# The opening of a two-block kernel by channel tiles: shift and scale per tile, and three first units with the contraction outside

## The chip, the cores and the metric

One core of a Trainium2 chip runs one program. The metric is the device time of one execution in microseconds (us); of the kernel before three runs are known. TensorE is PE in the profile (PEld is its weight load), VectorE is DVE, ScalarE is ACT, GpSimd is POOL and SyncE, which issues most of the loads, is SP.

## The reference

Two transformer-like blocks run one after the other on x of 512 x 1024 in fp32. The part that matters is the start of the first block:

```python
mod = (jax.nn.silu(c) @ w_ada[i] + b_ada[i])[:, None, :]
shift_m, scale_m, gate_m, shift_f, scale_f, gate_f = jnp.split(mod, N_MOD, axis=-1)
h = rmsnorm(x, norm_mix_w[i]) * (1.0 + scale_m) + shift_m
x = x + gate_m * hybrid_mixer(h, w_in[i], ...)
```

`hybrid_mixer` multiplies h by `w_in`. Of the product, one part (dt, 32 columns) gives the time steps of a state-space scan, one part (x, B, C) goes through a causal convolution over four time steps and a silu, and one part (z) is a gate. The scan runs in chunks of 128 tokens, for four groups of heads. The rest of the first block and the whole second block (mLSTM, windowed attention, feed-forward) follow.

## The kernel before

x lies transposed in SBUF: 128 channels on the partitions, 8 channel tiles k, 512 tokens along the free dimension. Every weight is loaded in units of up to 128 x 2048 numbers (`load_unit`, SP), and every product is made from three matmuls: a weight is split into a high part in fp32r (`split_hi`, ACT) and a low part (`split_lo`, POOL: raw minus high, in pieces of 128 x 512), and the activations likewise into `h_hi` and `h_lo`. PE runs a unit tile by tile: for each tile all eight k, and for each k high by high, low activations by high weights, and high by low weights (`project`, L857 and L853). `main` are four PSUM banks for units, `aux` A to D four banks for everything else; `bank_use` gives their uses in order.

The order is written out by hand. A unit has `mid` and `end` steps: PE runs them behind the first and the second half of the unit's matmuls, ACT, DVE and POOL run their own part of them, each engine in the order of its program. The first units are DT (32 columns), X0 and X1 (256 columns each), BC (256), Z0 and Z1 (one matrix in two halves of the contraction). Their steps: `dt_turn` and `dt_gates` (mid of X0) make the time steps; `dt_sums` (mid of X1) their sums along a chunk; `seg_rows` (end of X1) and `seg_fill` (mid of BC, on POOL, four multiplications of 64 x 1024) make the operands of the decay, which PE needs in `ssd_scores` (end of Z0, L1065 and L1066); `xs_turn` (g, t) transposes the t-th tile of x of group g.

A tile of X0, X1 or BC is convolved by ACT and DVE together (`convolve`): ACT scales it into `tmp` (L1324), DVE adds three shifted products (L1840), ACT takes the tanh (L1336), and DVE multiplies (L1865) when the next convolution begins (`finish_silu`). `tmp` has two slots for this, so a convolution that comes two after another waits until PE has transposed the earlier one (`read_by_pe(turn_of[cn - 2], 0)`). ACT splits the weights of the unit after next at the start of a unit, that is at X1 for BC, at BC for Z0 and at Z0 for Z1, in front of that unit's own convolutions. POOL does the same with its low parts, in front of that unit's `mid` steps.

The opening ahead of DT: SP loads the parameters, the constants, x in one piece, and then `w_ada`'s scale columns and shift columns, eight pieces of 128 x 1024 each (`ada_first`), with at most four of them under way. DVE sums each set over the contraction by eight passes of 128 x 1024 (`add_piece`, L2006 and L2008), PE sums over the partitions (`ada_sum`, L1010). The norm's squares are made by ACT (L1465) and summed by PE (L1002); the root and the reciprocal are taken on 128 x 512 (L1474, L2046). Then, for each k, DVE multiplies x by scale and root (L2071), ACT adds the shift for the high part (L1482), and DVE makes the low part (L2076); DT's matmuls follow k by k.

## Time and profile before

| | us |
|---|---|
| median of three runs (lowest to highest) | 1754.83 (1752.57 to 1756.19) |
| the profiled execution | 1754.44 |
| its span in the trace | 1752.3 |
| PE busy | 1661.3 (95% of the span) |
| DVE busy | 868.2 (50%) |
| POOL busy | 807.0 (46%) |
| ACT busy | 652.1 (37%) |

Busy time is the sum of an engine's instructions. PE's instructions overlap one another by design, so its share says that it seldom waits, not how much of its peak is used. Times in a list of instructions count from the start of the span; 2.1 us of the profiled execution lie outside of the span. The granted clock is given as a share of the full clock of TensorE: 1.00 is 2.4 GHz, 0.50 is 1.2 GHz.

### The profile page before, as it was taken

Reading aid. Unit: us, or ns where it says so; the run is one execution under the profiler, and the core shown is the slowest. Engines: PE = TensorE matmul, PEld = TensorE weight load, DVE = VectorE, ACT = ScalarE, POOL = GpSimd, SP = SyncE. Lnnn points to the kernel's source line nnn. Section 1 sums busy time; section 2 is a strip of 40 time slices with the busy share of each in tenths; the row PEclk is TensorE's granted clock in tenths of the full one; section 3 lists DMA queues with packets and bytes.
Section 4 is the critical chain, followed back from the end, with each engine's and each line's share of the span. In section 5 each row is a group of like instructions: output and inputs, shape, how many; then the busy total and the mean of one; then the engine's idle time right before and its main releaser. Section 6 shows DMA issues by size and latency. Waiting matters only on the chain.

```text
span 1752.3 us, 21948 instructions
## 1 busy us (share of the span) xinstructions
PE 1661.3 (95%) x8074; PEld 1373.7 (78%) x8074; DVE 868.2 (50%) x1222; ACT 652.1 (37%) x1019; POOL 807.0 (46%) x666
## 2 busy tenths in 40 slices
PE   2898999999999999999999999989879999999997
PEld 1676878787878888888888889778758888888886
DVE  5546554555385445643335434586575754113324
ACT  3444434343323322542124323355225543334431
POOL 1274555546445545454454454232334555444444
PEclk8899999999999999999999999999989999999999
DMA  8120222112225445244545542221102143232221
GB/s 333 45 76 29 93 73 74 72 72 97 73 72 212 167 147 198 99 163 167 180 163 189 192 156 87 74 73 49 49 24 72 51 166 106 85 111 97 90 99 64
DMA packets 36392, 194.40 MB, mean 111 GB/s; under 512 B 4032, under 2 KB 6336, under 8 KB 20928
## 3 DMA queue, kind: packets, MB, share of 16 engines
q1 hardware_dynamic: 24768, 151.06, 24.0%
q10 hardware_dynamic: 11520, 41.95, 7.0%
q8 instruction: 65, 1.06, 0.2%
q14 instruction: 39, 0.32, 0.1%
HBM read 190.90 MB, written 2.10 MB: 110 GB/s over the span
## 4 chain that ended last, share of the span: by engine, by line
PE 83%; DVE 10%; ACT 2%; issue 2%; DMA 1%; POOL 0%; SPq 0%; DVEq 0%; ACTq 0%; POOLq 0%
PE main L857 63%; PE main L853 8%; PE main L850 2%; PE auxB L1010 1%; PE auxD L1089 1%; PE main L916 1%; DVE tmp L2390 1%; DMA ada_first<-w_ada 1%; PE auxD L1154 1%; DVE tmp L1840 1%; DVE ysum L2096 1%; PE auxC L1082 1%; PE auxB L1076 1%; DVE ada_first L2008 1%; ACT w_hi L1303 0%
## 5 line engine op out<-in xcount | busy, mean ns | idle before, releaser
L666 POOL TENSOR_TENSOR w_lo<-raw,w_hi 128x512 fp32r<-128x512 f32 (+1 forms) x522 | 693.6, 1361 | 747.4 <-ACT w_hi L1303 743.6
L857 PE MATMUL main<-h_hi,w_hi 128*128 128x512 f32 (+1 forms) x1088 | 429.9, 395 | 5.5 <-ACT h_hi L1482 4.8
L857 PE MATMUL main<-h_lo,w_hi 128*128 128x512 f32 (+1 forms) x1088 | 425.8, 391 | 0.0
L857 PE MATMUL main<-h_hi,w_lo 128*128 128x512 f32 (+1 forms) x1088 | 425.8, 391 | 0.0
L1303 ACT ACTIVATE w_hi<-raw 128x1024 fp32r<-128x1024 f32 (+2 forms) x268 | 258.1, 1011 | 243.7 <-PE main L857 180.0
L857 PEld LDWEIGHTS main<-h_hi,w_hi 128*128 128x128 f32 (+1 forms) x1088 | 204.4, 188 | 53.4 <-issue 7.2
L857 PEld LDWEIGHTS main<-h_hi,w_lo 128*128 128x128 f32 (+1 forms) x1088 | 204.2, 188 | 45.5 <-issue 0.8
L857 PEld LDWEIGHTS main<-h_lo,w_hi 128*128 128x128 f32 (+1 forms) x1088 | 204.3, 188 | 42.2 <-issue 0.2
L1983 DVE SCALAR_TENSOR_TENSOR tmp<-main,par,tmp 128x511 f32<-128x511 f32 x88 | 65.9, 749 | 165.5 <-ACT tmp L1415 164.0
L2008 DVE SCALAR_TENSOR_TENSOR ada_acc<-ada_raw,cs,ada_acc 128x1024 f32<-128x1024 f32 x70 | 106.7, 1524 | 35.1 <-DMA ada_raw<-w_ada 26.1
L1840 DVE SCALAR_TENSOR_TENSOR tmp<-main,half,tmp 128x511 f32<-128x511 f32 (+2 forms) x96 | 71.8, 748 | 44.2 <-ACT tmp L1324 41.8
L853 PE MATMUL main<-w_hi,h_hi 128*128 128x512 f32 x224 | 90.5, 404 | 0.0
L853 PE MATMUL main<-w_lo,h_hi 128*128 128x512 f32 x224 | 88.8, 396 | 0.0
L853 PE MATMUL main<-w_hi,h_lo 128*128 128x512 f32 x224 | 88.5, 395 | 0.0
L857 PE MATMUL main<-f_hi,w_hi 128*128 128x512 f32 x224 | 87.5, 391 | 0.0
L857 PE MATMUL main<-f_hi,w_lo 128*128 128x512 f32 x224 | 87.2, 389 | 0.0
L857 PE MATMUL main<-f_lo,w_hi 128*128 128x512 f32 x224 | 87.2, 389 | 0.0
L1934 DVE TENSOR_TENSOR tmp<-tmp 128x512 f32<-128x512 f32 x32 | 34.8, 1087 | 79.4 <-ACT f_hi L1385 79.1
L857 PE MATMUL main<-g_hi,w_hi 128*128 128x512 f32 x154 | 59.9, 389 | 0.0
L857 PE MATMUL main<-g_lo,w_hi 128*128 128x512 f32 x154 | 59.9, 389 | 0.0
L857 PE MATMUL main<-g_hi,w_lo 128*128 128x512 f32 x154 | 59.9, 389 | 0.0
L1381 ACT ACTIVATE tmp<-main 128x512 f32<-128x512 f32 x32 | 19.1, 598 | 94.7 <-PE main L857 92.7
(468 smaller groups left out, 2717.6 us busy)
## 6 DMA issues: line engine op xcount, KB each, us to landing
raw<-stream SPq DMA_DIRECT2D x118, 1024.0 KB, 4.8
ada_raw<-w_ada ACTq DMA_DIRECT2D x80, 512.0 KB, 4.6
ada_first<-w_ada SPq DMA_DIRECT2D x16, 512.0 KB, 6.9
raw<-stream SPq DMA_DIRECT2D x8, 768.0 KB, 4.2
raw<-stream SPq DMA_DIRECT2D x8, 640.0 KB, 3.9
x<-x_in SPq DMA_DIRECT2D x2, 2048.0 KB, 9.8
out<-x SPq DMA_DIRECT2D x16, 128.0 KB, 1.8
con<-consts SPq DMA_DIRECT2D x1, 486.0 KB, 4.0
```

What stands on the lines that cost most here:

```text
L666: nc.gpsimd.tensor_tensor(w_lo[:, s, a:b], raw[:, s, a:b], w_hi[:, s, a:b], ALU.subtract).then_inc(lo_done, 1)
L850: ins = nc.tensor.matmul(bank[:, 0:SEQ // 2], w[:, k, chunk(t % 2)], a[:, ka_, half_cols[t // 2]], start=start, stop=stop)
L853: ins = nc.tensor.matmul(bank[:, 0:u.cols], a[:, ka_, chunk(t)], w[:, k, :], start=start, stop=stop)
L857: ins = nc.tensor.matmul(bank[0:n, :], w[:, k, col:col + n], a[:, ka_, :], start=start, stop=stop)
L916: ins = nc.tensor.matmul(bank[:, half_cols[h]], w[:, k, chunk(t)], a[:, k, half_cols[h]], start=start, stop=stop)
L1010: ins = nc.tensor.matmul(bank[:, t:t + 1], acc[:, chunk(t)], ones[:, 0:1], start=True, stop=True)
L1303: run_act(w_hi[:, s, a:b], raw[:, s, a:b], ACT.Copy).then_inc(hi_done, 1)
L1381: link(run_act(tmp[:, n % 2, :], bank[:, :], ACT.Relu))
L1840: ins = stt(acc[:, d:SEQ], bank[:, 0:SEQ - d], w[:, 3 - d:4 - d], acc[:, d:SEQ], ALU.mult, ALU.add)
L1934: link(tt(tmp[:, 2 + n % 2, :], tmp[:, n % 2, :], tmp[:, n % 2, :], ALU.mult))
L1983: link(stt(acc[:, d:SEQ], bank[:, 0:SEQ - d], wt, acc[:, d:SEQ], ALU.mult, ALU.add))
L2008: link(stt(acc, src, c, acc, ALU.mult, ALU.add))
```

## The change

The opening is turned by 90 degrees. `w_ada`'s shift and scale columns are packed so that one load brings the 128 shift columns and the 128 scale columns of one channel tile, for all of the contraction (units AD, 128 x 2048 each). DVE sums such a tile in eight passes of 128 x 256 (`ada_of_tile`), PE sums it over the partitions (`ada_columns`), and DVE makes the tile's product at once (`first_product`). From the third tile on, the sums of tile k + 1 stand ahead of the product of tile k. ACT makes the high part and a biased copy, POOL makes the low part from both (`first_low`).

The norm's squares are added on DVE, the root and the reciprocal are taken on 128 x 4, and PE spreads the result over a bank. x is loaded in four pieces.

DT, X0 and X1 are multiplied together with the contraction outside: for each k, first the three tiles of DT and X0, then (one k behind) the two of X1. DT's product lies in `aux` A, its weights in `yt_lo`. The low parts of X0 and X1 are made on POOL between those of h. The steps of group 0 are moved: `xs_turn` (0, 0) and (0, 1) to the middle of BC, (0, 2) and (0, 3) to its end, `dt_sums` to the middle of BC, `seg_rows` and `seg_fill` to the middle of Z0. The constant part of `seg_first` and `seg_last` is copied by ACT between the high parts of h.

```diff
+    u += [Unit("AD", "w_ada", 0, KD, [(P * k, P, 0), (D_MODEL + P * k, P, 0)], "h", tag=k) for k in range(KD)]
...
-    before[0] += all_sums(0) + [("norm", 0)]
     mid[find("X0")] += [("dt_turn", 0), ("dt_gates", 0)]
-    mid[find("X1")] += [("dt_sums", 0)]
-    end[find("X1")] += [("seg_rows", 0)]
-    mid[find("BC")] += [("seg_fill", 0)]
+    mid[find("BC")] += [("dt_sums", 0)]
+    mid[find("Z0")] += [("seg_rows", 0), ("seg_fill", 0)]
     for g in range(GROUPS):
         for t in range(4):
-            slot(2 * find("X1", g) + t).append(("xs_turn", (g, t)))
+            if g:
+                slot(2 * find("X1", g) + t).append(("xs_turn", (g, t)))
+            else:
+                slot(2 * find("BC") + (0, 0, 1, 1)[t]).append(("xs_turn", (g, t)))
         end[find("BC", g)] += [("silu", g)]
         mid[find("Z0", g)] += [("b_turn", g)]
...
-            "att_join": "A", "cross": "CADB", "sum3": "D"}
+            "att_join": "A", "cross": "CADB", "sum3": "D", "norm0": "CD"}
...
-            banks = "DB"[item[1] % 2]
-        elif name == "sumsq":
-            banks = "D" if item == (0, 0) else ""
+            banks = "DB"[item[1] % 2] if item[0] else "DBCA"[item[1]]
+        elif name == "ad":
+            banks = "BC"[item % 2]
...
+
+        def weights(u):
+
+            k = u.kn * u.cols
+            return dt_weights if u.n == 0 else (w_hi[:, u.n % 2, 0:k], w_lo[:, u.n % 2, 0:k])
+
+        def first_slot(k):
...
-            sp.dma_start(x[:, :, :], x_in).then_inc(x_in_sem, 16)
-            AHEAD = 4
-            for s in (1, 0):
-                load_unit(units[1 - s])
-                for k in range(KD):
-
-                    i = KD * (1 - s) + k - AHEAD
-                    if i >= 0:
-                        sp.wait_ge(first_in[i % KD], 16 * (i // KD + 1))
-                    sp.dma_start(ada_first[:, KD * s + k, :],
-                                 w_ada[P * k:P * (k + 1), ADA_COLS * s:ADA_COLS * (s + 1)]).then_inc(first_in[k], 16)
+            for q in range(4):
+                sp.dma_start(x[:, 2 * q:2 * q + 2, :], x_in[:, 2 * q:2 * q + 2, :]).then_inc(x_first[q], 16)
+            load_unit(units[0])
+            for u in ada_units:
+                if u.tag in (1, 2):
+                    load_unit(units[u.tag])
+                sp.dma_start(ada_first[:, u.tag, :, :].rearrange("p q c -> p (q c)"), stream[u.n, :, :]).then_inc(first_in[u.tag], 16)
             for u in units:
                 if u.name == "OUT" and u.tag == 2:
 
                     sp.wait_ge(mx_lo, KD)
                     sp.dma_start(x[:, :, :], x_in).then_inc(x_back, 16)
-                if u.n >= 2:
+                if u.n >= 3:
                     load_unit(u)
             for h in range(2):
                 for k in OUT_ORDER:
...
+            split_lo(units[1], 0, 2)
+            first_low(0)
+            split_lo(units[1], 2, 2)
+            split_lo(units[2], 0, 1)
+            first_low(1)
+            split_lo(units[2], 1, 1)
+            first_low(2)
+            split_lo(units[2], 2, 1)
+            first_low(3)
+            split_lo(units[2], 3, 1)
+            for k in range(4, KD):
+                first_low(k)
             for u in units:
                 run(before[u.n])
                 if u.n - 1 in crossing and u.name == "FU":
                     cross5()
                 elif u.n - 1 in crossing:
                     odd_lows(crossing[u.n - 1])
-                if u.n + 1 < len(units):
+                if 1 < u.n < len(units) - 1:
                     split_lo(units[u.n + 1])
                 run(sorted(mid[u.n], key=xdt_first))
                 run(sorted(end[u.n], key=xdt_first))
...
-                    return
-                if item == sum_stage(i):
-                    bank, full = take(("sumsq", item), 0)
-                for k in range(2 * pair, 2 * pair + 2):
-                    pe.wait_ge(norm_sq, KD * i + k + 1)
-                    ins = nc.tensor.matmul(aux["D"][:, :], ones, tmp[:, k % 2, :], start=(k == 0), stop=(k == KD - 1))
-                    ins.then_inc(norm_use if k < KD - 1 else aux_full["D"], 1)
+            def first_units():
+
...
+                def tiles_of(ns, k):
+
+                    jobs = []
+                    for n in ns:
+                        u = units[n]
+                        wh, wl = (w.rearrange("p (k c) -> p k c", k=KD) for w in weights(u))
+                        for t in range(u.n_tiles):
+                            rows = min(P, u.cols)
+                            bank = aux["A"] if n == 0 else main[(u.job0 + t) % 4]
+                            jobs.append((u, t, bank[0:rows, :], wh[:, k, P * t:P * t + rows], wl[:, k, P * t:P * t + rows]))
+                    for n in ns:
+                        pe.wait_ge(hi_done, high_parts(units[n], (k + 1) * units[n].cols))
+                    pe.wait_ge(norm_hi, k + 1)
+                    for u, t, to, wh, wl in jobs:
+                        nc.tensor.matmul(to, wh, h_hi[:, k, :], start=(k == 0), stop=False)
+                    for n in ns:
+                        pe.wait_ge(lo_done, low_pieces(units[n], k))
+                    for u, t, to, wh, wl in jobs:
+                        nc.tensor.matmul(to, wl, h_hi[:, k, :], start=False, stop=False)
+                    pe.wait_ge(norm_lo, k + 1)
+                    for u, t, to, wh, wl in jobs:
+                        ins = nc.tensor.matmul(to, wh, h_lo[:, k, :], start=False, stop=(k == KD - 1))
+                        if k == KD - 1:
+                            ins.then_inc(main_full[(u.job0 + t) % 4], 1)
+
+                for _ in range(16):
+                    nc.tensor.matmul(main[1][:, 0:P], ident, ident, start=True, stop=True)
+                bank, full = take(("norm0", 0), 0)
+                pe.wait_ge(add_first, KD - 1)
+                for c in range(TC):
+                    ins = nc.tensor.matmul(bank[:, chunk(c)], rstd[:, chunk(c)], ones, start=True, stop=True)
+                ins.then_inc(full, 1)
+                bank, full = take(("norm0", 0), 1)
+                pe.wait_ge(inv_first, 1)
+                for c in range(TC):
+                    ins = nc.tensor.matmul(bank[:, chunk(c)], r_col[:, c:c + 1].to_broadcast([P, P]), ident, start=True, stop=True)
+                ins.then_inc(full, 1)
+                for _ in range(8):
+                    nc.tensor.matmul(main[1][:, 0:P], ident, ident, start=True, stop=True)
+                ada_columns(0)
+                tiles_of((0, 1), 0)
+                ada_columns(1)
+                tiles_of((0, 1), 1)
+                ada_columns(2)
+                tiles_of((2,), 0)
+                for k in range(2, KD):
+                    if k + 1 < KD:
+                        ada_columns(k + 1)
+                    tiles_of((0, 1), k)
+                    tiles_of((2,), k - 1)
+                tiles_of((2,), KD - 1)
 
             def ada_sum(s, n):
                 bank, full = take(("ada_sum", s), 0)
-                pe.wait_ge(ada_ready, s + 1 if s > 1 else 2 - s)
-                acc = ada_acc if s > 1 else ada_first[:, KD * s, :]
+                pe.wait_ge(ada_ready, s - 1)
                 for t in range(KD):
-                    ins = nc.tensor.matmul(bank[:, t:t + 1], acc[:, chunk(t)], ones[:, 0:1], start=True, stop=True)
+                    ins = nc.tensor.matmul(bank[:, t:t + 1], ada_acc[:, chunk(t)], ones[:, 0:1], start=True, stop=True)
                 ins.then_inc(full, 1)
 
...
-                    run(before[u.n])
+                run(before[u.n])
+                if u.n < 3:
+                    run(mid[u.n])
...
@@ -1446,40 +1520,53 @@
...
-                        act.wait_ge(norm_tmp, KD * m + k + 1)
-                        run_act(h_hi[:, k, :], tmp[:, 2 + k % 2, :], ACT.Identity, bias=shift[:, k:k + 1]).then_inc(norm_hi, 1)
+
+            def first_norm():
+
+                def high(k):
+                    act.wait_ge(norm_tmp, k + 1)
+                    run_act(h_hi[:, k, :], first_slot(k), ACT.Identity, bias=mod_at(0)[:, k:k + 1]).then_inc(norm_hi, 1)
+                    run_act(first_slot(k), first_slot(k), ACT.Identity, bias=mod_at(0)[:, k:k + 1]).then_inc(id_first, 1)
+
+                act.wait_ge(both_in, 1)
+                run_act(weight_both, weight_both, ACT.Sqrt, bias=pc("eps2"))
+                for k in range(KD):
+                    act.wait_ge(x_first[k // 2], 16)
+                    if k >= 3:
+                        act.wait_ge(add_first, k - 2)
+                    run_act(tmp[:, k % 2, :] if k else rstd[:, :], x[:, k, :], ACT.Square).then_inc(norm_sq, 1)
+                split_hi(units[0])
+                bank, free = full(("norm0", 0), 0)
+                link(run_act(root, bank[:, :].rearrange("p (c t) -> p c t", c=TC)[:, :, 0], ACT.Sqrt, bias=NORM_EPS_OF[0],
+                             scale=1.0 / D_MODEL))
+                act.sem_inc(free, 1)
+                act.sem_inc(norm_rt, 1)
+                split_hi(units[1])
+                high(0)
+                split_hi(units[2])
+                for k in range(1, KD):
+                    high(k)
+                    if k < TC + 1:
+                        ins = run_act(seg_rhs[k - 1][2 * HEADS:P, :, :], over64(cc("slot_of")[2 * HEADS:P, :], P), ACT.Copy)
+                        if k == TC:
+                            ins.then_inc(seg_set, 1)
 
             def root_half_of(i, h, b):
...
             for u in units:
-                run(before[u.n] if u.n else before[0][KD // 2:])
-                if 0 < u.n < len(units) - 1 and u.n - 1 not in crossing:
+                run(before[u.n])
+                if 1 < u.n < len(units) - 1 and u.n - 1 not in crossing:
                     split_hi(units[u.n + 1])
                 if u.n in crossing:
                     if u.name == "WO":
...
                     convolve(u, t)
                 elif u.name == "DT":
-                    bank, free = tile(j)
-                    link(nc.vector.tensor_copy(sq_out[0:HEADS, :], bank[0:HEADS, :]))
...
                 else:
-                    link(stt(acc, src, c, acc, ALU.mult, ALU.add))
+                    link(stt(ada_acc[:, :], src, c, ada_acc[:, :], ALU.mult, ALU.add))
+
+            def ada_of_tile(k):
+
+                acc = ada_first[:, k, 0, :]
+                dve.wait_ge(first_in[k], 16)
+                link(ts(acc, acc, cs[:, 0, 0:1], None, ALU.mult))
+                for q in range(1, KD):
+                    link(stt(acc, ada_first[:, k, q, :], cs[:, 0, q:q + 1], acc, ALU.mult, ALU.add))
+                dve.sem_inc(ad_acc, 1)
+
+            def first_product(k):
+
+                bank, free = full(("ad", k), 0)
+                spread, spread_free = full(("norm0", 0), 1)
+                tt(mod_at(0)[:, k:k + 1], bank[:, 0:1], pc("b_ada", k, k + 1), ALU.add)
+                link(stt(mul[:, 0, k:k + 1], bank[:, P:P + 1], mod_at(1)[:, k:k + 1], pc("norm_mix", k, k + 1), ALU.add, ALU.mult))
+                dve.sem_inc(free, 1)
+                if k >= 4:
+                    dve.wait_ge(norm_lo, k - 3)
+                ins = stt(first_slot(k), x[:, k, :], mul[:, 0, k:k + 1], spread[:, :], ALU.mult, ALU.mult)
+                if k == KD - 1:
+                    link(ins)
+                    dve.sem_inc(spread_free, 1)
+                    dve.sem_inc(norm_tmp, 1)
+                else:
+                    ins.then_inc(norm_tmp, 1)
+
+            def first_norm():
+
+                for k in range(1, KD):
+                    dve.wait_ge(norm_sq, k + 1)
+                    link(tt(rstd[:, :], rstd[:, :], tmp[:, k % 2, :], ALU.add))
+                    dve.sem_inc(add_first, 1)
+                dve.wait_ge(norm_rt, 1)
+                nc.vector.reciprocal(r_col, root).then_inc(inv_first, 1)
+                for k in range(2):
+                    ada_of_tile(k)
...
                 run(before[u.n])
                 if u.n in crossing:

```

## Rows read from the trace of the kernel before

**Rows 1.** The page: the chain that ended last, its shares of the span by engine.

```profile
PE 83%; DVE 10%; ACT 2%; issue 2%; DMA 1%; POOL 0%; SPq 0%; DVEq 0%; ACTq 0%; POOLq 0%
```

**Rows 2.** List of instructions of the opening: start us, us, engine, line, operation [idle before].

```profile
11.96 1.15 ACT L1465 ACTIVATE tmp<-x 128x512 f32<-128x512 f32 x2 [2.46 <-DMA x<-x_in]
34.86 9.21 DVE L2008 SCALAR_TENSOR_TENSOR ada_first<-ada_first,cs 128x1024 f32<-128x1024 f32 x7
48.11 0.17 DVE L2023 TENSOR_TENSOR mod<-auxB,par 128x8 f32<-128x8 f32 x1 [3.40 <-PE auxB L1010]
48.52 1.41 DVE L2071 SCALAR_TENSOR_TENSOR tmp<-x,mul,rstd 128x512 f32<-128x512 f32 x2 [0.24 <-DVE mod L2023]
```

**Rows 3.** Stretches: us, busy us (instructions) by engine, granted clock, DMA share, GB/s.

```profile
0.00:20.00 20.00, 7.27 (x12) 2.76 (x12) 6.57 (x16) 9.50 (x14) 0.29 (x5) 1.00 0.89 323
```

**Rows 4.** DVE's groups by line and shape: xcount | busy us, mean ns | idle before.

```profile
L2252 DVE SCALAR_TENSOR_TENSOR h_lo<-tmp,mod,h_hi 128x256 fp32r<-128x256 f32 x8 | 3.9, 490 | 0.9 <-ACT h_hi L1581 0.5 <-DVE rstd L2223 0.4
L2071 DVE SCALAR_TENSOR_TENSOR tmp<-x,mul,rstd 128x512 f32<-128x512 f32 x8 | 5.9, 751 | 0.5 <-DVE mod L2023 0.2
L2041 DVE TENSOR_TENSOR rstd<-rstd,tmp 128x512 f32<-128x512 f32 x22 | 21.2, 962 | 18.7 <-ACT tmp L1465 16.4 <-DVE x L1926 0.2 <-DVE x L1940 0.2
```

**Rows 5.** List of instructions around a later norm's root (columns as in rows 2).

```profile
708.84 0.42 DVE L2223 TENSOR_TENSOR rstd<-rstd,tmp 128x256 f32<-128x256 f32 x1 [0.64 <-ACT tmp L1571]
710.49 0.17 DVE L2229 RECIPROCAL small<-small 128x2 f32<-128x2 f32 x1 [1.22 <-ACT small L1577]
```

**Rows 6.** List of ACT's instructions behind the opening.

```profile
66.84 0.78 ACT L1324 ACTIVATE tmp<-main,half 128x512 f32<-128x512 f32 x1 [3.39 <-PE main L857]
77.50 1.99 ACT L1303 ACTIVATE w_hi<-raw 128x1024 fp32r<-128x1024 f32 x2
83.90 0.28 ACT L1615 ACTIVATE cdec<-auxA 128x128 f32<-128x128 f32 x1 [0.19 <-ACT xs_tok L1637]
85.15 0.30 ACT L1618 ACTIVATE edec<-edec 128x128 f32<-128x128 f32 x1
86.50 0.78 ACT L1324 ACTIVATE tmp<-main,half 128x512 f32<-128x512 f32 x1 [1.05 <-PE auxB L1042]
90.27 0.58 ACT L1637 ACTIVATE xs_tok<-auxB 128x512 f32<-128x512 f32 x1
91.04 0.60 ACT L1622 ACTIVATE yt_hi<-auxA 128x512 fp32r<-128x512 f32 x1 [0.20 <-ACT xs_tok L1637]
```

**Rows 7.** Lists of DVE's and POOL's instructions around 1124 us.

```profile
1121.04 0.29 DVE L1963 TENSOR_TENSOR hm<-tmp 128x128 f32<-128x128 f32 x1
1123.76 1.28 DVE L1963 TENSOR_TENSOR hm<-tmp 128x128 f32<-128x128 f32 x1
...
1123.59 5.19 POOL L666 TENSOR_TENSOR w_lo<-raw,w_hi 128x512 fp32r<-128x512 f32 x4 [10.69 <-ACT w_hi L1303]
```

**Rows 8.** PE: lists of its instructions and, last, the chain in order of time.

```profile
106.16 0.63 PE L1050 MATMUL auxA<-con,bc 128*128 128x128 f32 x4 [1.68 <-DVE bc L1865]
112.24 0.47 PE L1065 MATMUL auxB<-future_r,ident_r 128*128 128x512 f32 x1
...
133.40 5.46 PE main L857 x24
```

**Rows 9.** List of POOL's instructions behind the opening.

```profile
78.68 5.21 POOL L666 TENSOR_TENSOR w_lo<-raw,w_hi 128x512 fp32r<-128x512 f32 x4 [11.02 <-ACT w_hi L1303]
101.31 6.46 POOL L672 TENSOR_TENSOR seg_first<-yt_hi,con 64x1024 fp32r<-64x1024 f32 x3
107.84 1.89 POOL L672 TENSOR_TENSOR seg_last<-yt_hi,con 64x1024 fp32r<-64x1024 f32 x1
```

**Rows 10.** Stretches of an idle and a restarting PE (columns as in rows 3).

```profile
27.60:44.00 16.40, 0.00 (x0) 0.00 (x0) 13.03 (x9) 2.91 (x4) 4.82 (x4) 0.50 0.80 311
...
50.90:54.60 3.70, 3.69 (x8) 1.05 (x9) 3.63 (x6) 1.51 (x3) 0.00 (x0) 0.50 0.01 2
54.60:60.90 6.30, 4.30 (x16) 1.25 (x15) 5.56 (x8) 2.82 (x4) 0.00 (x0) 0.99 0.00 0
```

More of the change, by code:

```diff
@@ L318, in build @@
 def build(nc, stream, w_ada, w_ada2, x_in, params_in, consts_in, out):
-    units = plan_units()
+    units = [u for u in plan_units() if u.name != "AD"]
+    ada_units = [u for u in plan_units() if u.name == "AD"]
     before, mid, end, last, order = plan_steps(units)
     bank_use, used = {}, {b: 0 for b in "ABCD"}
-    for stage in before[0][:4] + [("ada_sum", 1), ("ada_sum", 0)] + [s for s in order if s not in before[0][:4]]:
+    for stage in [("norm0", 0)] + [("ad", k) for k in range(KD)] + order:
         bank_use[stage] = []
```

160 lines of the change are left out of this document (59 added, 101 removed).

## The prediction

> **What bounds the kernel now.** I read the page first, then the opening in stretches, then each engine's list of instructions up to 115 us. The chain that ended last is 83% PE [rows 1]: behind the opening the kernel is matmuls in a row, so what the opening gains or loses arrives at the end unless a later wait swallows it. The chain of the opening is DMA and DVE. DVE sums `w_ada` in long passes, seven of 128x1024 in 9.21 us, 1.32 each, and the first product follows at 48.52 [rows 2]. DT then trails product by product, and X0's first tile is taken over by ACT at 66.84 [rows 6]. I call that moment T0; it comes again after the change, so I work out two things: when T0 comes, and how long it is from T0 to the first scan matmul `L1065`, which before starts at 112.24 [rows 8]. Behind `L1065` the program is the same.
>
> **The change: when T0 comes.** The loads aren't what binds. Ahead of the first tile's megabyte lie 3.1 MB (parameters, constants, x, DT's weights); 4.1 MB at 323 GB/s [rows 3] from 2 us on land by 15. Further tiles need 3.2 us each, every second one at first with a unit's weights beside it: 6.5.
>
> The norm: ACT squares from 11.96 at about 0.6 each [rows 2], with x in quarters it starts earlier and has two squares left when the last quarter lands: 13.2. The last add, 0.96 [rows 4], gives 14.2. From an add to the inverse root of the same kind of sum it took 1.40 (708.84 + 0.42 to 710.49 + 0.17 [rows 5]), so DVE can begin on tile 0 at 15.6; its spread matmuls hide behind that tile.
>
> A tile is eight DVE passes of 128x256, each waiting for the one before. The nearest row is a pass of that size at 490 ns; I take 0.52 with the wait between linked passes (from the long passes' 1.32 less 768 columns at 1.02 ns, the difference of the 512- and 256-column rows, it would be 0.53 [rows 2, 4]). Eight are 4.16. (The first of a tile is a cheaper kind; that could save 1 us over all tiles.) The two column operations and the product: 48.11 to 48.52, then 0.75 [rows 2, 4], 1.15 together. That is 5.31 a tile and 42.5 for eight, where 16 long passes at 1.32 are at most 21.1 for the same sums. For the first two tiles nothing is looked ahead, so DVE also waits for PE's column sums, 0.7 each (two matmuls and the way there and back): 1.4. The last product would end at 15.6 + 42.5 + 1.4 = 59.5.
>
> This leaves out POOL, which did little in the opening before. Now it makes the low parts of X0 and X1 (8 subtractions of 128x512) and the eight low parts of h while DVE sums tiles. What this costs is in the trace: a 128x128 DVE operation that reads two SBUF tensors takes 0.29 alone and 1.28 as soon as POOL's subtractions run; POOL's four take 5.19, no more than the 5.21 elsewhere [rows 7, 9]. The short one pays, 1.0 for each POOL subtraction. Following POOL's written order, 13 of the 16 fall into a tile's sums (one in tile 0, four in tile 1, two each in 2, 4 and 5, one each in 6 and 7; the others meet a product, whose second input lies in PSUM, or come after the last). 13 us; bounds: 0 if 128x256 passes escape it, 16 if each waits for a whole subtraction of 1.25. I take 13, by the row of short passes, since these are short too. Last product: 72.5.
>
> The tail: from the product before the last, ACT makes high part and biased copy (0.78 each by its nearest row [rows 6]), POOL the low (1.3 [rows 9]), then PE has 18 matmuls in its written order before X0 is done, at 5.46/24 = 0.2275 [rows 8] 4.1 us: 6.95, of which 1.15 lie before the last product's end. T0 = 72.5 + 5.8 = 78.3, 11.5 later than before; but X1 is done 2.7 later, at 81, where before it was done at about 86 (the turn behind it releases ACT at 86.50 [rows 6]).
>
> There is a rule that speaks against this part. The Trainium skill, "SBUF — State Buffer", section "Who interferes with whom", says that a DVE instruction with two SBUF inputs and a GpSimd instruction that reads SBUF exclude each other, and that the second to issue blocks until the first is done. By it each of the 13 would cost up to a whole subtraction, 16 us, and the time would be 3 us above my sum; the row above shows 1.0 and decides.
>
> **The change: from T0 to the scan.** Before, DT, X0 and X1 ran one after the other on PE, and the convolutions of one unit ran under the matmuls of the next. Now both units are full at nearly the same moment, and in the order written behind them the engines wait for one another in turn. ACT splits BC's weights only at unit X1, after both convolutions of X0. X1's convolutions reuse X0's `tmp`, and ACT and DVE so wait for `xs_turn` (0,0), which PE has been given behind the first half of BC. BC's convolutions in turn wait for (0,2) at BC's end. `seg_fill` now stands behind Z1's low parts on POOL. Added up from T0:
> - X0's two convolutions with `dt_gates` between them, to ACT's split for BC: 77.50 - 66.84 = 10.7 [rows 6].
> - split, first low piece: 1.2 + 1.3 = 2.5 [rows 6, 9]: 13.2. PE has been idle for 8 us.
> - the other 22 matmuls of BC's first half: 5.0, plus 0.9 because PE starts at the lower clock: 19.1. A turn and its way to ACT: 0.7. 19.8.
> - X1's two convolutions, 90.27 - 86.50 = 3.8 each [rows 6]: 27.4. ACT's split for Z0, 2.0: 29.4. BC's first convolution: 33.2.
> - two copies of turns (0.77 each, 90.27 to the next at 91.04), `dt_sums` on ACT and DVE 85.45 - 83.90 = 1.55 [rows 6]: 36.3.
> - BC's second convolution, with the multiply that is left of the first, 4.2: 40.5. Two more copies, 1.5: 42.0.
> - ACT's split for Z1 to POOL's start 1.2, POOL's four subtractions 5.2 [rows 9]: 48.4.
> - `seg_fill`: 101.31 + 6.46 + 1.9, with its memset, 8.6 [rows 9]: 57.0.
>
> PE gets Z0's second half done at about T0 + 50 and then waits. So `L1065` starts at 78.3 + 57.0 = 135.3, 23.1 later than before, though three units' matmuls were done earlier than X1's end before. In the kernel before the same things stood in PE's shadow: PE's one wait in that stretch was 1.68 [rows 8].
>
> PE enters the scan after some 7 us of waiting. After idle time the granted clock was 0.50, the lower level, and it stayed there for the first 3.7 us of matmuls [rows 10], half of which, 1.8, is lost again. Sum: 23.1 + 1.8 = 24.9, and 1754.44 of the profiled execution (0.39 below the median of its three runs) becomes 1779.3. Nothing further hides it: the stretch behind is the same chain of PE, DVE and ACT, started later. Costed at nothing: the moved constant copies on ACT (in its idle time between two products), 24 short matmuls to keep PE going, the removed matmuls of the squares (PE was waiting there), and the loads, which move past nothing that was due: SP's one new wait, for DT's low part, ends while two megabytes are still under way.
>
> **The rivals.**
> *Faster: the matmuls set the pace behind the units.* If ACT and DVE kept up, only PE's work would lie between X1's end and `L1065`: BC and Z0 10.9 each, turns and sums 4.9, 26.7 in all. From T0 = 78.3 that gives 107.7, 4.5 earlier than before, 1749.9; from 65.3 (no contention) 94.7, 1736.9. The point from which it decides: T0 to `L1065` under 33.9. The written order speaks against it, five convolutions of 3.8 in a row are 19 alone. For it: I may have read a wait too strictly.
> *No contention.* T0 = 65.3, `L1065` at 122.3, 1754.4 + 10.1 + 1.8 = 1766.3. For it: the rows of contention are of other passes than these.
> *The opening's matmuls all run at the lower clock.* Each tile's 15 matmuls are followed by a wait. The last 18 would cost 3.4 more and X1's 12 behind them hold `dt_turn` up by 2.3: 1782.7 to 1785. Against it: DT's matmuls, in bursts with waits, kept a granted clock of 0.99 once it was up [rows 10]. The Trainium skill, "TensorE: Matmul & The Clock Gate", section "HAM oscillation — how this bites in real kernels", tells of a kernel whose short bursts between waits for operands each start slow; by that this rival is what happens.
> *The change doesn't take effect as said.* If the units weren't done behind the tiles but after them, X0 and X1 would end 10 us later still: over 1785.
>
> **How the numbers follow.** Forecast 0.55, no contention 0.18, lower clock 0.12, faster 0.10, the rest (not as said, or a later wait swallowing most) 0.05. Forecast, no contention and lower clock hold 0.85; with the cheaper first pass, the 16 us of full blocking, and up to 4 us of later waits that may shrink, they reach from 1760 to 1787. 0.2% is 3.5 us, about what a measurement of this kernel can tell from no change. Faster by more: 0.10; within: 0.04 (no contention and a swallowed part); slower: 0.86.
>
> **What would show it.** DVE's 128x256 passes at 0.48 alone and about 1.5 under POOL; the last first product near 72 (60 without contention); ACT's identity for X0 near 78; PE idle for 8 us ahead of BC and for 7 ahead of `L1065`, there waiting for POOL's `seg_last`; `L1065` near 135. It is wrong if ACT's convolutions of X1 start before BC's first half is through, if `seg_fill` is done before Z0's matmuls, or if a later wait (PE's ahead of the first `ssd_turn`) shrinks by more than half.

## The result, and the profile after

The changed kernel takes 1783.8 us (median of four runs, 1782.2 to 1785.8), the kernel before, run beside it, 1753.7; the ratio is 1.0172, 95% interval 1.0160 to 1.0184. The forecast was 1779.3. The two profiled executions took 1754.44 and 1783.51 us, 29.1 apart where 24.9 had been forecast.

| profiled execution, us | before | forecast | after |
|---|---|---|---|
| T0: ACT takes X0's first tile over | 66.84 | 78.3 | 78.96 |
| first scan matmul (`L1065`, now `L1137`) | 112.24 | 135.3 | 137.18 |
| from T0 to it | 45.4 | 57.0 | 58.2 |
| from it to the end of the execution | 1642.2 | 1644.0 | 1646.3 |

The page's chain of work that ended last, against rows 1: PE's share is 3 points lower, and DMA, 1% before, is no longer in it.

```profile
PE 80%; DVE 9%; ACT 2%; issue 2%; POOL 0%; DVEq 0%; ACTq 0%; POOLq 0%
```

DVE's list in the opening (start, duration, line, shape, count). Seven passes of a tile alone take 3.61, 0.516 each; with two POOL subtractions among them 5.41, with four 7.18. There are 64 short passes in place of 16 of 1.32 [rows 2]. The last product ends at 73.11.

```profile
16.62 5.38 DVE L2097 SCALAR_TENSOR_TENSOR ada_first<-ada_first,cs 128x256 f32<-128x256 f32 x7
...
24.35 7.18 DVE L2097 SCALAR_TENSOR_TENSOR ada_first<-ada_first,cs 128x256 f32<-128x256 f32 x7
...
34.44 5.41 DVE L2097 SCALAR_TENSOR_TENSOR ada_first<-ada_first,cs 128x256 f32<-128x256 f32 x7
40.38 3.61 DVE L2097 SCALAR_TENSOR_TENSOR ada_first<-ada_first,cs 128x256 f32<-128x256 f32 x7
...
72.36 0.75 DVE L2109 SCALAR_TENSOR_TENSOR tmp<-x,mul,auxD 128x512 f32<-128x512 f32 x1
```

POOL's list beside it: tile 1's four subtractions are the one of 25.50 and the three of 26.98; none falls into the passes at 40.38. A subtraction takes 1.42 to 1.52 here, and 1.29 at the end of the opening, where no sums run beside it.

```profile
25.50 1.52 POOL L682 TENSOR_TENSOR h_lo<-tmp,h_hi 128x512 fp32r<-128x512 f32 x1 [3.77 <-ACT tmp L1546]
26.98 4.26 POOL L678 TENSOR_TENSOR w_lo<-raw,w_hi 128x512 fp32r<-128x512 f32 x3
35.58 1.52 POOL L682 TENSOR_TENSOR h_lo<-tmp,h_hi 128x512 fp32r<-128x512 f32 x1 [4.34 <-ACT tmp L1546]
37.06 1.46 POOL L678 TENSOR_TENSOR w_lo<-raw,w_hi 128x512 fp32r<-128x512 f32 x1
46.84 1.52 POOL L682 TENSOR_TENSOR h_lo<-tmp,h_hi 128x512 fp32r<-128x512 f32 x1 [8.31 <-ACT tmp L1546]
```

ACT behind T0 (rows 6 before): the split for BC comes 10.66 behind T0, then ACT waits 7.75 for `xs_turn` (0,0), and BC's second convolution (117.26) waits again.

```profile
78.96 0.78 ACT L1398 ACTIVATE tmp<-main,half 128x512 f32<-128x512 f32 x1 [4.34 <-PE main L1047]
...
89.62 1.99 ACT L1377 ACTIVATE w_hi<-raw 128x1024 fp32r<-128x1024 f32 x2
99.36 0.78 ACT L1398 ACTIVATE tmp<-main,half 128x512 f32<-128x512 f32 x1 [7.75 <-issue]
...
117.26 0.78 ACT L1398 ACTIVATE tmp<-main,half 128x512 f32<-128x512 f32 x1 [1.65 <-DVE bc L1947]
...
122.67 2.01 ACT L1377 ACTIVATE w_hi<-raw 128x1024 fp32r<-128x1024 f32 x2 [0.27 <-ACT xs_tok L1724]
```

PE's list in the same stretch, its waits. Before, its one wait of over 1 us between T0 and the scan was 1.68 [rows 8]; now they are 8.55 for BC's weights, 8.97 ahead of `xs_turn` (0,3), and 4.76 ahead of the scan. The last has no releaser in the list; POOL's list shows `seg_last` ending at 137.03.

```profile
90.81 0.76 PE L880 MATMUL main<-h_hi,w_hi 128*128 128x512 f32 x1 [8.55 <-ACT w_hi L1377]
...
116.05 1.12 PE L1114 MATMUL auxA<-con,tmp 128*128 128x128 f32 x4 [8.97 <-DVEq L2405]
...
126.06 0.66 PE L1105 MATMUL auxA<-con,seg_left 128*128 128x128 f32 x4 [0.73 <-ACTq L1734]
...
137.18 0.76 PE L1137 MATMUL auxB<-future_r,ident_r 128*128 128x512 f32 x1 [4.76 <-issue]
137.74 0.63 PE L1138 MATMUL auxB<-seg_first,seg_lhs 128*128 128x512 f32 x1
...
142.38 0.39 PE L876 MATMUL main<-w_lo,h_hi 128*128 128x512 f32 x1
```

Until 142 the scan's matmuls are 0.43 apart, then 0.23; the granted clock from 137.18 to 146.18 was 0.71, and 1.00 in the same stretch before (112.24 to 118.87). Matched against the list of before, PE is 24.9 late at the scan, 27.3 late at the first state product (`L1082`, now `L1154`: 118.87 before, 146.18 now) and 28.4 late behind the next wait of 4, where 11 matmuls run at the slow pace and before 6 did. The end is 29.1 late. That wait stands ahead of the first `ssd_turn` and has hardly shrunk (the first line is of the kernel before):

```profile
150.28 1.11 PE L1098 MATMUL auxA<-con,z 128*128 128x128 f32 x4 [4.21 <-DVEq L2328]
177.59 1.12 PE L1170 MATMUL auxA<-con,z 128*128 128x128 f32 x4 [4.03 <-DVEq L2423]
```

### The profile page after: what moved, and what is told of

Same layout as the page of the kernel before. It is cut to its first block, busy times and chain, and to the rows that moved or that the text cites. A ratio compares the mean times of both kernels' runs of the same rounds, so it can differ in the third digit from the quotient of the medians.

```text
span 1781.7 us, 22137 instructions
## 1 busy us (share of the span) xinstructions
PE 1679.1 (94%) x8122; PEld 1392.2 (78%) x8122; DVE 887.8 (50%) x1283; ACT 657.6 (37%) x1027; POOL 817.3 (46%) x674
## 4 chain that ended last, share of the span: by engine, by line
PE 80%; DVE 9%; ACT 2%; issue 2%; POOL 0%; DVEq 0%; ACTq 0%; POOLq 0%
PE main L880 60%; PE main L876 8%; PE main L873 2%; PE auxD L1161 1%; PE main L939 1%; PE auxB L1082 1%; DVE tmp L1922 1%; PE auxD L1226 1%; DVE ysum L2191 1%; ACT w_hi L1377 1%; PE auxC L1154 1%; DVE tmp L2485 1%; PE auxB L1148 0%; PE auxB L1200 0%; DVE x L2172 0%
## 5 line engine op out<-in xcount | busy, mean ns | idle before, releaser
L678 POOL TENSOR_TENSOR w_lo<-raw,w_hi 128x512 fp32r<-128x512 f32 x521 | 692.0, 1359 | 713.4 <-ACT w_hi L1377 709.9
L880 PE MATMUL main<-h_hi,w_hi 128*128 128x512 f32 (+1 forms) x1048 | 414.7, 396 | 8.6 <-ACT w_hi L1377 8.6
L880 PE MATMUL main<-h_hi,w_lo 128*128 128x512 f32 (+1 forms) x1048 | 410.7, 392 | 0.1
L880 PE MATMUL main<-h_lo,w_hi 128*128 128x512 f32 (+1 forms) x1048 | 410.4, 392 | 0.0
L880 PEld LDWEIGHTS main<-h_hi,w_hi 128*128 128x128 f32 (+1 forms) x1048 | 198.1, 189 | 51.0 <-issue 10.0
L880 PEld LDWEIGHTS main<-h_hi,w_lo 128*128 128x128 f32 (+1 forms) x1048 | 197.5, 188 | 43.6 <-POOL w_lo L678 0.9
L880 PEld LDWEIGHTS main<-h_lo,w_hi 128*128 128x128 f32 (+1 forms) x1048 | 198.1, 189 | 41.2 <-issue 0.2
```

What stands on the lines that cost most here:

```text
L678: nc.gpsimd.tensor_tensor(lo[:, a:b], raw[:, s, a:b], hi[:, a:b], ALU.subtract).then_inc(lo_done, 1)
L880: ins = nc.tensor.matmul(bank[0:n, :], w[:, k, col:col + n], a[:, ka_, :], start=start, stop=stop)
```

## The experiments

All times are in us. T0 and the scan's start are those of the profiled execution, and "rest" is its time less the scan's start; the median is that of all runs of the kernel.

| kernel | T0 | scan | T0 to scan | rest | median |
|---|---|---|---|---|---|
| before | 66.84 | 112.24 | 45.4 | 1642.2 | 1753.7 |
| after | 78.96 | 137.18 | 58.2 | 1646.3 | 1783.8 |
| zero lows | 67.73 | 126.04 | 58.3 | 1645.5 | 1771.9 |
| copied lows | 68.83 | 127.23 | 58.4 | 1646.5 | 1773.7 (one run) |
| steps back | 79.61 | 124.75 | 45.1 | 1641.8 | 1766.8 |
| other bank | 80.70 | 138.15 | 57.5 | 1644.2 | 1782.3 (one run) |
| warm | 78.71 | 137.50 | 58.8 | 1642.0 | 1781.0 |
| hybrid | 74.88 | 133.26 | 58.4 | 1647.5 | 1774.2 |
| other order | 78.32 | 118.81 | 40.5 | 1642.6 | 1762.0 |
| both | 73.86 | 113.54 | 39.7 | 1641.7 | 1753.4 |
| later X1 | 81.46 | 122.83 | 41.4 | 1642.4 | 1763.6 |
| later X1, warm | 69.32 | 110.65 | 41.3 | 1642.4 | 1758.7 |
| wide sums, 5 | 64.65 | 106.02 | 41.4 | 1643.8 | 1748.2 |
| wide sums, 6 | 66.89 | 108.21 | 41.3 | 1644.4 | 1751.7 |

**Is it POOL that lengthens DVE's passes?**

```diff
-  nc.gpsimd.tensor_tensor(lo[:, a:b], raw[:, s, a:b], hi[:, a:b], ALU.subtract)   # X0, X1; first_low alike
+  nc.gpsimd.memset(lo[:, a:b].bitcast(F32), 0.0)
```

> The changed kernel, but POOL fills the low parts of X0's and X1's weights and of the first h with zeros in place of its 16 subtractions (this part of the computation is left out), so that in the opening POOL reads nothing of SBUF. Theory (each subtraction costs DVE's 128x256 passes 0.9 us, 13 of them fall into a tile's sums): a tile's seven passes take 3.6 everywhere, the last product ends near 61 (73.1 in the changed kernel), ACT takes X0 over near 66.5 (78.96), the first scan matmul starts near 125 (137.18), and the kernel takes 1771 us. Rival (the long tiles come from waits for PE's column sums or for a slot, not from POOL): the last product stays at 71 to 73 and the time at 1782 to 1784.

1771.9, ratio to before 1.0104 (1.0087 to 1.0120). DVE's list: every tile's passes take 3.61.

```profile
17.87 3.61 DVE L2100 SCALAR_TENSOR_TENSOR ada_first<-ada_first,cs 128x256 f32<-128x256 f32 x7
...
24.60 3.61 DVE L2100 SCALAR_TENSOR_TENSOR ada_first<-ada_first,cs 128x256 f32<-128x256 f32 x7
...
61.69 0.75 DVE L2112 SCALAR_TENSOR_TENSOR tmp<-x,mul,auxD 128x512 f32<-128x512 f32 x1
```

The changed kernel's passes of all tiles sum to 41.4, these to 28.9: 12.5 for 14 subtractions (two fall into tile 0), 0.90 each. From the first of them to the end of the last product it is 11.9 less, as DVE waits 0.6 longer for PE's first sums. The order behind the opening is untouched, and T0 to the scan stays 58.3. The rival falls.

```diff
+  nc.gpsimd.tensor_copy(lo[:, a:b], raw[:, s, a:b])   # in place of the subtraction; first_low alike
```

> As the run with zeros, but POOL copies one operand (the raw weight, or the biased h) to the low part in place of the subtraction; the low parts are wrong by that, which is the part of the computation that is changed. POOL so reads one operand in SBUF instead of two. Theory A (any reading by POOL holds DVE's passes up): a tile's seven passes take 4.1 to 5.4 where two copies fall into them, the last product ends at 67 to 73 and the time is 1776 to 1784. Theory B (it takes POOL operations with two inputs): the passes take 3.6 as with zeros, the last product ends near 62 and the time is 1771 to 1773.

Neither theory as it was put. DVE's list has 4.07 for a tile with two copies and 4.53 for one with four: 0.23 lost per copy, a quarter of what a subtraction costs. The copies themselves take 0.80 to 0.87 under the passes and 0.61 after them.

```profile
16.86 4.07 DVE L2100 SCALAR_TENSOR_TENSOR ada_first<-ada_first,cs 128x256 f32<-128x256 f32 x7
...
23.26 4.53 DVE L2100 SCALAR_TENSOR_TENSOR ada_first<-ada_first,cs 128x256 f32<-128x256 f32 x7
```

A fill, which reads nothing, costs DVE nothing (0.53 each, passes 3.61); an operation that reads does cost. The Trainium skill, "SBUF — State Buffer", section "Who interferes with whom", says the same of which pairs contend: DVE with two SBUF inputs against a GpSimd instruction that reads SBUF, not one that only writes. Of the size the runs show less than a whole GpSimd instruction each: 0.90 of a subtraction of 1.3 to 1.5, and 0.23 of a copy of 0.61 to 0.87.

**Is it the moved steps that stretch T0 to the scan?**

```diff
-    mid[find("BC")] += [("dt_sums", 0)]
-    mid[find("Z0")] += [("seg_rows", 0), ("seg_fill", 0)]
+    mid[find("X1")] += [("dt_sums", 0)]
+    end[find("X1")] += [("seg_rows", 0)]
+    mid[find("BC")] += [("seg_fill", 0)]
...
-                slot(2 * find("BC") + (0, 0, 1, 1)[t]).append(("xs_turn", (g, t)))
+                slot(2 * find("X1", g) + t).append(("xs_turn", (g, t)))
```

> The changed kernel with the moved steps of group 0 put back to where they stood before: dt_sums and xs_turn (0,0) to the middle of X1, seg_rows and xs_turn (0,1) to its end, xs_turn (0,2) and seg_fill to the middle of BC, (0,3) to its end. Theory (from T0, ACT's identity for X0's first tile, to the scan the written order costs 58 us): T0 stays at 79; X1's convolutions no longer wait for half of BC, POOL has seg_fill done before Z0's matmuls end, and T0 to the first scan matmul falls to 39 to 42; that matmul starts at 118 to 121, with PE hardly waiting there, and the time is 1764 to 1767. Rival (three units that come full together are too much for ACT and DVE in any order, five convolutions of 3.8 and the splits in a row): 54 or more from T0, over 1779.

1766.8, 1.0072 (1.0057 to 1.0087). T0 to the scan is 13.1 shorter. That is 3 less than expected, because PE has no matmuls of X1 left to run between the steps and stands 5.83 ahead of BC for `seg_rows`:

```profile
87.57 1.09 PE L1112 MATMUL auxD<-con,tmp 128*128 128x128 f32 x4 [4.68 <-DVE tmp L1945]
...
98.65 1.11 PE L1103 MATMUL auxA<-con,seg_left 128*128 128x128 f32 x4 [5.83 <-DVEq L2403]
...
124.75 0.47 PE L1135 MATMUL auxB<-future_r,ident_r 128*128 128x512 f32 x1
```

PE doesn't wait ahead of the scan here. From the scan to the first state product it takes 6.6, as before, in place of the changed kernel's 9.0, and the rest is 1641.8.

**What does the shared bank cost?** `"DBCA"` becomes `"DBCD"` for group 0's `xs_turn`.

> The changed kernel, with xs_turn (0,3) in aux bank D, which (0,0) has left, in place of bank A, which dt_sums holds until DVE's last operation. Theory (PE stood behind that bank, and BC's second convolution behind PE): xs_turn (0,3) starts near 113.5 in place of 116.05, BC's second identity near 115.5 in place of 117.26, and the first scan matmul near 135.4 in place of 137.18; the time falls by about 1.8, which only the trace can tell. Rival (ACT is late for that identity anyway): it stays at 117 and the scan at 137.

T0 came 1.7 later in this execution, and the first half of BC took PE longer (8.23 from its first matmul to `xs_turn` (0,0), against 7.55: 10 matmuls at the slow pace in place of 7). Both lie ahead of what the edit changes, so the times count from X1's first convolution on ACT (99.36 in the changed kernel, 101.77 here). The turn (0,3) comes at 13.8 (16.7 in the changed kernel), BC's second convolution at 16.2 (17.9), the scan at 36.4 (37.8). In the four other kernels with the changed kernel's order, that convolution also comes at 17.9. So the bank costs 1.7 there, about what was expected, and 1.4 of it arrives at the scan. ACT no longer waits for that convolution, and the rival falls. PE's wait ahead of the turn is now for the bank that ACT empties just then. A gain of 1.4 can't be told from the time of one run.

```profile
101.77 0.78 ACT L1398 ACTIVATE tmp<-main,half 128x512 f32<-128x512 f32 x1 [8.42 <-issue]
...
117.94 0.76 ACT L1398 ACTIVATE tmp<-main,half 128x512 f32<-128x512 f32 x1
```

```profile
115.60 1.11 PE L1114 MATMUL auxD<-con,tmp 128*128 128x128 f32 x4 [6.08 <-ACTq L1726]
...
138.15 0.77 PE L1137 MATMUL auxB<-future_r,ident_r 128*128 128x512 f32 x1 [5.33 <-issue]
```

**Is the loss behind the scan's start the clock?**

```diff
+                if n == 0:
+                    spare, _ = take(("ssd_scores", i), 1)
+                    for _ in range(WARM):   # 24
+                        nc.tensor.matmul(spare[:, 0:P], ident, ident, start=True, stop=True)
```

> The changed kernel with 24 matmuls of 128x128 into a spare bank while PE waits ahead of the first scan matmul (4.76 us). Theory (what is lost behind the scan's start is the restart at half clock): the matmuls behind it run 0.23 apart in place of 0.43 from the start, the stretch from the first scan matmul to ssd_out shrinks by 2.4 us, and the time is 1780 to 1781.2; the second restart 40 us later, 1.1 us longer in the changed kernel than before, stays. Rival (the loss behind the scan's start is of another kind, or the added matmuls only push the scan back): 1783 to 1784.

1781.0, 1.0152 (1.0137 to 1.0167): 2.8 less than the changed kernel. The idle matmuls (the list counts each twice) fill the wait and push the scan back by 0.6 (58.8 from T0), but behind them the matmuls are 0.23 apart at once, and the granted clock from 137.50 to 144.12 is 1.00. From the scan to the first state product it takes 6.6 in place of 9.0. The second restart was expected to stay as it was: from `ssd_turn` to the next product with the state it takes 8.0 here, 8.6 in the changed kernel and 7.5 before.

```profile
132.22 5.52 PE L1135 MATMUL auxB<-con 128*128 128x128 f32 x48
137.50 0.47 PE L1142 MATMUL auxB<-future_r,ident_r 128*128 128x512 f32 x1
137.81 0.39 PE L1143 MATMUL auxB<-seg_first,seg_lhs 128*128 128x512 f32 x1
138.04 0.39 PE L1142 MATMUL auxC<-future_r,ident_r 128*128 128x512 f32 x1
```

**Can the opening be made shorter?** DVE sums five pieces of a tile, PE adds the other three to the column sums (`SUMMED` is 5):

```diff
-                        ins = nc.tensor.matmul(bank[:, chunk(t)], ada_first[:, k, 0, chunk(t)], ones, start=True, stop=True)
+                        for q in range(SUMMED - 1, KD):
+                            q0 = q if q >= SUMMED else 0
+                            col = cs[:, 0, q:q + 1] if q0 else ones[:, 0:1]
+                            ins = nc.tensor.matmul(bank[:, P * t:P * t + 1], ada_first[:, k, q0, chunk(t)], col, ...)
```

> The changed kernel, with DVE summing only five of a tile's eight pieces (five passes in place of eight); PE adds the other three in the column sums (four matmuls of one column for shift and for scale, the first against ones, the others against silu(c)). Theory (DVE's passes with POOL's subtractions among them set the opening's pace): a tile takes 5 to 5.5 us in place of 7.1, the last product ends near 60 (73.1), T0 is 64 to 67 (78.96), from T0 to the first scan matmul it stays 58, and the time is 1769 to 1772. Rival (PE's 15 matmuls and the column sums then set the pace, at half clock, about 10 us a tile): T0 stays over 76 and the time over 1780.

1774.2, 1.0115 (1.0100 to 1.0131): 9.6 less than the changed kernel, where 12 to 15 had been expected. The profiled execution, 1780.8, was the longest of the four (the others took 1773.0 to 1774.2), so its T0 of 74.9 may be late for this kernel. In it PE became the bound: a tile costs it 5.2 at full clock, 1.70 of that for the column sums. Its granted clock was 0.67 from 20 to 40 us and 0.74 from 40 to 60, as the rival said in part, and then, with the same sums, 1.00. The list of stretches (us, then busy us by PE, PEld, DVE, ACT, POOL, granted clock, DMA share, GB/s):

```profile
40.00:60.00 20.00, 20.00 (x96) 17.03 (x97) 13.06 (x27) 7.17 (x9) 7.36 (x5) 0.74 0.14 53
60.00:70.00 10.00, 10.00 (x62) 8.49 (x61) 4.82 (x12) 2.68 (x4) 2.78 (x2) 1.00 0.00 0
```

**Another order behind the opening** (from T0 on; the opening is the changed kernel's, and `xs_turn` (0,3) is in bank D as in the run above):

```diff
+                slot(2 * find("X1") + (0, 1, 3, 4)[t]).append(("xs_turn", (g, t)))     # and dt_sums, seg_rows, seg_fill as before
+        (mid if g else end)[find("Z0", g)] += [("b_turn", g)]
+AHEAD = {(1, 0): 3, (1, 1): 4, (3, 1): 5}   # ACT, convolve: behind the identity of (unit, tile) split_hi(units[...])
+    # PE: project(BC, 0), mid steps of X1, project(BC, 1), end steps of X1 and BC
+    # POOL: split_lo(BC) at X0, (Z0) at X1, seg_fill, then (Z1)
```

> The changed kernel's opening with another order behind it: the steps of group 0 where they stood before, but on PE those of X1's middle behind the first half of BC and those of X1's end behind BC, xs_turn (0,2) at BC's end, (0,3) in the middle of Z0, b_turn of group 0 at Z0's end; ACT splits BC, Z0 and Z1 between a convolution's identity and its tanh (X0's two and BC's second), where it waits for DVE; POOL makes their low parts at once, and seg_fill ahead of Z1's. Theory (from T0 the written order costs 58, and 45 with the steps back, in which PE still waited 5.8 for seg_rows ahead of BC and b_turn held up half of Z0): T0 79, PE starts BC near T0 + 4, the first scan matmul stands at T0 + 37 to 40, the time is 1759 to 1762. Rival (ACT's and DVE's six convolutions in a row are the bound whatever PE's order): 44 to 46 from T0, 1766 to 1768.

1762.0, 1.0049 (1.0035 to 1.0062). From T0 to the scan it is 40.5; PE starts BC 3.6 behind T0 (81.94). BC's start and the time are what the theory said, the scan comes 0.5 later, and the rival falls. What PE still waits for is a `main` bank that BC's first convolution empties (3.31 in Z0).

```profile
109.27 0.80 PE L885 MATMUL main<-w_hi,h_hi 128*128 128x512 f32 x1 [3.31 <-DVEq L1945]
...
118.81 0.48 PE L1146 MATMUL auxB<-future_r,ident_r 128*128 128x512 f32 x1
```

> Both together: five DVE passes a tile with the rest of the sum on PE, and the other order behind the opening. Theory (the two losses are in different stretches and add up): T0 64 to 67, the first scan matmul at 102 to 106 (before: 112.24), the time 1743 to 1748, below the kernel before. Rival (with T0 earlier the loads of BC and Z0, which wait for the low parts of X0 and X1, are late): BC starts over 10 us behind T0, the time is 1750 to 1756.

1753.4, ratio 1.0004 (0.9995 to 1.0012): no difference from the kernel before that could be measured. The order behind T0 did its part (39.7), T0 came at 73.9 and not at 64 to 67: PE is again full from 40 to 60, at a granted clock of 0.77. The time lies in the rival's range, but its late loads aren't the reason: BC starts 3.6 behind T0 (77.48).

X1 then leaves the opening: its matmuls run behind X0's, where PE waited for ACT, and DVE sums four pieces. The second of the two kernels also has 24 idle matmuls at the start in place of 16 and 8.

> As the run with both, but X1 is taken out of the opening: its 48 matmuls run as an ordinary unit behind X0, where PE waited for ACT, its low parts are made on POOL behind the last low part of h, and DVE sums four pieces of a tile (PE the other four). In the run with both, PE set the opening's pace: 3.4 us of matmuls and 1.7 of column sums a tile at full clock. Theory (PE's share falls to 2.05 + 2.1 a tile, DVE's to 3.2 and one or two subtractions, and X1's 10.9 us lie under ACT's 10.7 for X0's convolutions): a tile takes 4.2 to 5, T0 is 58 to 63 (74 to 75 with both), the first scan matmul stands at T0 + 40, at 98 to 103, and the time is 1739 to 1746. Rival (each tile's matmuls run at half clock between waits, or X1 behind X0 holds BC and Z0 up): over 1750.

> The same, with 24 idle matmuls of 128x128 at the start in place of 16 and none of the 8 behind the spread of the root, which stood 3.6 us in front of the first column sums. Theory (the first tile's sums then start when DVE has them): the first product comes 2 to 3 us earlier, and if PE then sets the pace all of it reaches the end: 1737 to 1744. Rival (PE then runs at half clock for longer and gives it back): no less than the run beside it.

1763.6 (1.0051, 1.0038 to 1.0064; the profiled execution, 1765.2, is the longest of five) and 1758.7 (1.0024, 1.0014 to 1.0035; its twelve runs reach from 1753.0, the profiled one, to 1763.2); both missed. The lists of stretches show PE full from 40 to 60 with a granted clock of 0.59 in the first kernel and 0.64 in the second:

```profile
40.00:60.00 20.00, 20.00 (x91) 17.74 (x90) 9.13 (x23) 7.16 (x9) 4.53 (x3) 0.59 0.00 1
40.00:60.00 20.00, 20.00 (x92) 16.70 (x92) 8.54 (x24) 6.40 (x9) 5.32 (x4) 0.64 0.00 1
```

The same stretch had 0.83 in the changed kernel, 0.74 in the hybrid. So, in the second kernel, the column sums were made 128 columns wide again, as the changed kernel has them, with five or six pieces on DVE:

```diff
-  col = cs[:, 0, q:q + 1] if q0 else ones[:, 0:1]                      # into bank[:, P * t:P * t + 1]
+  col = cs[:, 0, q:q + 1].to_broadcast([P, P]) if q0 else ones         # into bank[:, chunk(t)]
```

> As the last run, but the column sums on PE are again 128 columns wide (the column of silu(c) is repeated 128 times), and DVE sums five pieces of a tile, PE the other three. In the runs with sums of one column the granted clock stood at 0.59 to 0.67 from 20 to 60 us while PE's records filled the time; with the changed kernel's sums of 128 columns it was 0.66 and 0.83. Theory (PE's clock fell because of the sums of one column): the granted clock from 40 to 60 us is over 0.9, PE has 2.05 + 2.4 us a tile and DVE 4.6, the last product ends near 56, T0 is 59 to 62, the first scan matmul 99 to 103, the time 1741 to 1747, below the kernel before. Rival (the clock is low because PE waits a little for every tile, whatever the sums are): 0.6 to 0.7 again, T0 over 68 and the time over 1752.

> The same with six pieces on DVE and two on PE, so that DVE (5.1 us a tile) waits less for PE (2.05 + 1.8). Theory: T0 61 to 64, the time 1743 to 1749. Rival (clock low whatever the sums are): with less to do PE still keeps up, 3.85 at full clock and 7.7 at half, T0 over 70 and the time over 1752.

1748.2, ratio 0.9961 (0.9949 to 0.9974), and 1751.7, 0.9983 (0.9974 to 0.9992). The granted clock from 40 to 60 is 1.00 in both; a tile takes 4.65 with five pieces, product to product:

```profile
40.00:60.00 20.00, 17.42 (x109) 13.84 (x109) 16.87 (x35) 9.71 (x13) 6.06 (x4) 1.00 0.00 1
```

```profile
44.08 0.75 DVE L2125 SCALAR_TENSOR_TENSOR tmp<-x,mul,auxD 128x512 f32<-128x512 f32 x1
...
48.73 0.75 DVE L2125 SCALAR_TENSOR_TENSOR tmp<-x,mul,auxD 128x512 f32<-128x512 f32 x1
```

With five pieces the new opening beats both kernels, by 6 us against before and by 36 against the changed one. Both times are above what was expected, and T0 is 3 late with either (64.65 and 66.89). With five pieces DVE waits 3.93 and 3.62 for the column sums of the first two tiles, which PE runs at a granted clock of 0.75 (20 to 40 us). That the width of the sums is what raised the clock isn't shown: DVE also makes one pass a tile more than in the kernel with 0.64, and in the hybrid the clock was 1.00 from 60 to 70 with sums of one column. The expectation's 0.59 to 0.67 leaves out the 0.74 of the hybrid and the 0.77 of the kernel with both.

## Why the prediction was right, and where it was off

*The bound.* That what the opening gains or loses arrives at the end held in all fourteen kernels: with the scan's start between 106 and 138, the rest is 1641.7 to 1644.4 where PE waits less than 1 us ahead of the scan or is kept busy there, and 1644.2 to 1647.5 in the five where it waits about 5. None of the three signs of being wrong came: ACT's convolutions of X1 start at 99.36, behind BC's first half, `seg_fill` ends at 137.03, behind Z0's matmuls (132.4), and the wait ahead of the first `ssd_turn` is 4.03 (4.21 before).

*T0.* Forecast 78.3, measured 78.96. DVE began 0.7 later than forecast (the first of the seven passes stands between 15.96 and 18.17 in these runs, so a microsecond is chance). The tile without POOL took what was worked out, 5.3 from the start of its sums to the start of the next tile's (39.99 to 45.30); the two waits for PE's sums took 2.3, not 1.4. The step that carried the sum, 13 subtractions of 1.0 read from one row of another shape [rows 7], measured 14 of 0.90, 12.5: that there is such a cost was reasoned, that its size came out so close is luck. The prediction also let POOL pay nothing, but its subtractions grew too, from 1.29 to between 1.42 and 1.52. The rival without contention falls: zeros in place of subtractions are its world, and there the time is 1771.9.

*T0 to the scan.* Forecast 57.0, measured 58.2. Up to BC's first convolution each step was within 0.6. The step that failed is the fifth, two copies of turns and `dt_sums` up to 36.3: it let BC's second convolution follow `dt_sums` on ACT, and left out that `xs_turn` (0,3) is put in bank A, which `dt_sums` holds until DVE's last operation. The convolution began at 38.3. From the first copy (112.50) the step took 4.8; with another bank it took 3.0, where the prediction has 3.1. So the bank is 1.7 of the 2.0, and 0.3 was there before. 0.8 came back behind it, 0.5 of that between the split for Z1 and the scan. PE had Z0 done 53.5 behind T0, not 50, and so waited 4.76 ahead of the scan, not 7.

*The restart.* The term of 1.8, half of 3.7 us at the lower clock, was mis-sized: at the scan it is 2.4 (9.0 against 6.6 with PE kept busy). That this is the clock is shown by the warm kernel. In the five kernels with the wait it is 1.8 to 2.8. Then 1.1 more is lost at the next wait, where the lower clock lasted for 11 matmuls and not for 6. This stretch, though, takes from 7.5 to 8.8 over the fourteen kernels, 8.5 in those with wide sums, where PE had hardly waited ahead of the scan. So no run ties the 1.1 to the change, and its cause stays open. Of the 4.2 that the forecast fell short, 1.9 had been lost at the scan's start and 0.6 is the term above; the 1.1 and 0.7 behind it were not in the sum.

*The rivals.* The matmuls don't set the pace: T0 to the scan is 58.2, far from the 33.9 at which that decides, and even in the other order 40. The lower clock for all of the opening's matmuls: the granted clock from 40 to 70 was 0.83, and the last 18 matmuls ran 0.23 apart; the forecast time of that rival (1782.7 to 1785) holds the measured one, but its mechanism isn't what made it. The Trainium skill, "TensorE: Matmul & The Clock Gate", section "HAM oscillation — how this bites in real kernels", tells of a kernel in which each burst between waits starts slow; the first tiles agree with that (0.66 from 20 to 40 us), the last one doesn't. The units were done behind the tiles as said: X1's last matmul ends at 81.9, forecast 81.

## What to carry to other kernels

Before a chain of DMA waits is replaced by many short DVE passes, add up what POOL reads beside them: here each subtraction took 0.90 us from DVE, 12 of the 29 us. Three units finished together are worth nothing if the steps behind them are written so that ACT, DVE, PE and POOL wait in turn: the same opening with another order was 22 us faster. Idle time of PE just ahead of a dense stretch costs more than itself: here a wait of about 5 us cost 1.8 to 2.8 on top, and idle matmuls in it took that back.

## What was not expected of the hardware

- A POOL copy (one operand read) under DVE's two-operand passes cost DVE 0.23, a subtraction (two operands) 0.90, a fill nothing.
- Column sums of one column on PE, with X1 out of the opening, went with a granted clock of 0.64 from 40 to 60 us while PE's records filled the whole stretch (20.00 of 20 us). With sums of 128 columns it was 1.00 at 17.42 us busy, and the kernel was 10 us faster. The two kernels also differ by one DVE pass a tile; the width alone wasn't tried.
- Behind waits of about the same length (3.7 to 4.2 us) ahead of the first `ssd_turn`, PE ran from 6 to 12 matmuls at the slow pace before they came 0.23 apart.
